# Routed experts in blocks of two halves of 64 slots, with a second accumulator

## The chip, the cores and the metric

The kernel runs on one core of one Trainium2 chip. The metric is the device time of one execution in microseconds (us). The engines are TensorE (PE, with its weight loads shown as PEld), VectorE (DVE), ScalarE (ACT), GpSimd (POOL) and SyncE (SP, which here only issues transfers).

## The reference

One decoder layer over 1024 tokens of width 1024, all in float32: a conditioning vector gives shift, scale and gate; a mixing sub-layer (RWKV-7 heads, stick-breaking attention, causal pooling, one output projection); and a mixture-of-experts sub-layer; then a final RMSNorm. The change lies in the mixture of experts:

```python
scores = sigmoid(hf @ w_router)            # 64 experts, group-limited, top 6 of them per token
# per expert e, over the tokens that chose it:
yb = (silu(xb @ w_gate[e]) * (xb @ w_up[e])) @ w_down[e]     # 1024 -> 256 -> 1024
y[token] += yb * weight_of(token, e)
out = rms_norm(x1 + gate * (routed + shared)) * g_final
```

There are 1024 x 6 = 6144 (token, expert) pairs. The weights of one expert are three matrices of 1 MiB, 3.15 MB together, 201 MB for all 64.

The router of the reference, run on the inputs that it sets up, gives these numbers of tokens for experts 0 to 63:

```
43 113 145 163 196 43 149 135 65 106 101 65 176 68 214 203
66 116 18 49 105 59 96 92 51 257 74 164 72 88 69 59
65 71 157 48 29 79 99 24 54 99 75 76 178 71 77 122
100 57 70 152 50 76 48 107 76 39 105 131 123 103 14 149
```

## The kernel before, in words

The kernel is a sequence of stages, each an `nc.Block()` in which every engine runs its own program, ordered by semaphores.

**The stage "outproj"** (from L1277) multiplies by the output projection, writes the rows of the residual to DRAM (L1304), and writes a tile of zeros over the padding rows of the gathered rows `hpad` and of the accumulator `accd` (L1296).

**The stage "route"** (from L1436) computes the scores, picks the experts, and gives each pair a slot. Each expert gets whole blocks of 128 slots: L1696 counts blocks of an expert with one comparison per multiple of 128. One-hot products on TensorE (L1574) put token number and weight of each slot into the tile `slots`, one column per block; the one-hot tile over blocks has NB = 112 columns per token tile (L1715). VectorE then computes (L1720 to L1734) a table `btab` of four rows per block: the expert, its weight buffer, whether it is new, and the number of blocks. It is turned to one partition by TensorE (L1580) and copied by L1739. On VectorE each instruction of this stage waits for the one ahead of it.

**The stage "experts"** first computes the shared expert (L1896), adds it to the residual in `srows`, eight tiles in `hT`, and stores these rows into `accd`. Then comes a loop over the blocks, four to a round, with these programs:

- SP (L1820, L1823) waits until the down product of four blocks ago has been issued (`down_done`), then fetches gate, up and down weights of the block's expert into one of four buffers (WBUF = 4). The transfer is skipped where the expert is the same as before.
- POOL gathers 128 rows of the block three ahead into `ex_x` (L1862), then takes the block before, waits for its result `y`, scatters it with an add into `accd` (L1870), and waits until that transfer has landed before it goes on.
- PE does for block b, in this order: gate and up product (L1913, 8 contraction steps of 128 columns by 512), transposes of the gathered rows of block b + 1 (L1881), down product of block b - 1 (L1925, 2 halves by 2 steps), and the transposes of the hidden rows of b (L1933).
- ACT does the sigmoid (L1954), half the copy of the transposed rows (L1956) and the copy of the transposed hidden rows (L1961). DVE does the two products of the SwiGLU (L1991, L1993), the other half of the copy (L1995), and the scaling of the result into `y` (L2002).

A float32 matmul is written once in the code and shows as two MATMUL instructions and two weight loads in the trace.

**The stage "final"** loads the eight tiles of `accd`, and computes per tile: sum of squares and root on ACT (L2037, L2038), reciprocal and scaling on DVE (L2050, L2051), a store.

Of the kernel before, what the change touches and what calls it, by code (L numbers as in the profile page):

```python
# [18 lines left out]
F32 = mybir.dt.float32  # L19
I32 = mybir.dt.int32  # L20
# [5 lines left out]
P = 128  # L26
# [49 lines left out]
def build(nc, ins, out, known, stop=None, dump=None):  # L76
# [19 lines left out]
    FD = f["w_exp_gate"].shape[3]  # L96
    FK = FD // P
    NB = (T * TOPK + NE * P) // P
# [23 lines left out]
    accd = nc.dram_tensor("ffn_rows", [T + P, D], F32).ap()  # L122
# [13 lines left out]
    slots = at_ctx(top, "slots", [P, NB + 8, 2], I32)  # L136

    btab = at_ctx(top, "btab", [1, 4, NB + 8], I32)
# [1138 lines left out]
    with ExitStack() as s:  # L1277
# [12 lines left out]
        def _(sp):  # L1290
# [14 lines left out]
            sp.wait_ge(zsaved, 32)  # L1305
# [130 lines left out]
    with ExitStack() as s:  # L1436
# [40 lines left out]
        be = at_ctx(s, "rt_be", [P, 4])  # L1477
        buf_i = at_ctx(s, "rt_buffer_i", [P, 1], I32)
# [42 lines left out]
        def _(pe):  # L1521
# [57 lines left out]
            for x in range(4):  # L1579
                last = nc.tensor.matmul(bank[7][0:1, x * P:(x + 1) * P], be[:, x:x + 1], ident[:], start=True, stop=True,  # L1580
                                        skip_group_check=True)
# [30 lines left out]
        def _(dve):  # L1612
# [82 lines left out]
            for m in range(TT):  # L1695
                v(stt(out=nb_[:], in0=cnt[:], scalar=float(m * P), in1=nb_[:], op0=ALU.is_gt, op1=ALU.add))  # L1696
# [3 lines left out]
            v(ts(cnt[:], pst[:], float(P), None, ALU.mult))  # L1700
# [18 lines left out]

            v(ts(some[:], nb_[:], 0.0, None, ALU.is_gt))  # L1720
            v(ts(nb_[:], pend[:], blk_f[:, 0:1], None, ALU.is_le))
            v(tr(be[:, 0:1], nb_[:], AX.X, ALU.add))
            v(ts(be[:, 0:1], be[:, 0:1], float(NE - 1), None, ALU.min))

            v(tt(nb_[:], nb_[:], some[:], ALU.mult))
            v(tr(be[:, 1:2], nb_[:], AX.X, ALU.add))
            v(nc.vector.tensor_copy(buf_i[:], be[:, 1:2]))
            v(ts(buf_i[:], buf_i[:], WBUF - 1, None, ALU.bitwise_and))
            v(nc.vector.tensor_copy(be[:, 1:2], buf_i[:]))

            v(ts(nb_[:], pst[:], blk_f[:, 0:1], None, ALU.is_equal))
            v(tt(nb_[:], nb_[:], some[:], ALU.mult))
# [346 lines left out]
```

## Time and profile before

| | us |
|---|---|
| median of 3 runs (2234.45 to 2236.66) | 2235.93 |
| the profiled execution | 2224.2 |
| its span | 2222.4 |
| PE busy / DVE busy / ACT busy / POOL busy | 2006.0 / 850.9 / 505.3 / 408.5 |

The span ends 1.8 us short of the execution's time. The profiled execution is 11.7 us shorter than the median of the runs. The loop over expert blocks takes the stretch from about 1188 to about 2174 us. In rows with "busy, mean" the mean of a matmul is its length in a pipeline where each starts before the one ahead has ended; the distance between starts is what counts.

### The profile page before, as it was taken

To read this page: it belongs to the slowest core of one execution; us is meant where nothing else is said; L and a number is where in the kernel's file an instruction comes from. 1 tells how busy PE (TensorE), PEld (TensorE's weight loads), DVE (VectorE), ACT (ScalarE), POOL (GpSimd) and SP (SyncE) were. 2 spreads that over 40 slices of the span, in tenths; PEclk is the share of its full clock that TensorE was granted. 3 is DMA by queue.
4 is the path that set the end of the run, shared out by engine and by line. 5 is a ranking of instruction groups with operands and counts; after the bars stand their busy time and mean duration, and the time that the engine had idled before them with its cause. 6 is when DMAs were issued, how large, how long until landed. Compare 5 with 4: busy or idle time off the path is not lost. (4 is left out here: it accounts for less than half of the span.)

```text
span 2222.4 us, 35242 instructions
## 1 busy us (share of the span) xinstructions
PE 2006.0 (90%) x11206; PEld 1090.5 (49%) x11207; DVE 850.9 (38%) x1498; ACT 505.3 (23%) x940; POOL 408.5 (18%) x619
## 2 busy tenths in 40 slices
PE   6999988988889988997979999999999899999991
PEld 4434343555666566774454444544444444444440
DVE  6743435544455545104864222222222222222222
ACT  3353535133333333006100111111111001111012
POOL 0030202021111101000131222222222222222220
PEclk8899999889999999999999999999999999999995
DMA  9701001100101001403129889899898999989875
GB/s 383 279 1 28 0 0 30 30 1 2 32 3 31 2 2 41 175 0 123 48 86 331 253 254 303 257 349 343 245 277 279 303 319 279 347 277 322 274 199 188
DMA packets 207559, 372.02 MB, mean 167 GB/s; under 512 B 13808, under 2 KB 166768, under 8 KB 196720
## 3 DMA queue, kind: packets, MB, share of 16 engines
q1 hardware_dynamic: 180624, 276.37, 35.1%
q0 software_dynamic: 23616, 85.99, 15.8%
q10 hardware_dynamic: 3232, 8.42, 1.0%
q8 instruction: 64, 1.05, 0.2%
q14 instruction: 23, 0.19, 0.0%
HBM read 356.60 MB, written 64.49 MB: 189 GB/s over the span
## 5 line engine op out<-in xcount | busy, mean ns | idle before, releaser
L1913 PE MATMUL bank<-ex_wgu,ex_xT 128*128 x1280 | 564.2, 594 | 2.7 <-DMA ex_wd<-in_w_exp_down 2.7
L1913 PEld LDWEIGHTS bank<-ex_wgu,ex_xT 128*128 128x128 f32 x1280 | 238.2, 191 | 271.6 <-issue 271.6
L1925 PE MATMUL bank<-ex_wd,ex_hidT 128*128 x648 | 307.0, 618 | 3.3 <-issue 1.6
L1991 DVE TENSOR_TENSOR ex_sig<-ex_sig,bank 128x256 f32<-128x256 f32 x80 | 33.7, 421 | 531.5 <-ACT ex_sig L1954 531.5
L1925 PEld LDWEIGHTS bank<-ex_wd,ex_hidT 128*128 128x128 f32 x648 | 122.1, 199 | 132.1 <-issue 131.9
L1954 ACT ACTIVATE ex_sig<-bank 128x256 f32<-128x256 f32 x80 | 30.7, 384 | 515.1 <-PE bank L1913 515.1
L1858 POOL COPY ex_tok_in<-slots 128x1 int32 x80 | 14.7, 184 | 626.3 <-DMA ffn_rows<-mixed,ex_tok_out 287.9
L1881 PEld LDWEIGHTS bank<-ident,ex_x 128*128 128x128 f32 x648 | 84.6, 192 | 82.5 <-DMA ex_x<-h_rows,ex_tok_in 56.7
L1881 PE MATMUL bank<-ident,ex_x 128*128 128x128 f32 x648 | 90.6, 284 | 35.6 <-DMA ex_x<-h_rows,ex_tok_in 35.4
L1339 PE MATMUL bank<-mixed,wo 128*128 128x512 f32 x256 | 111.2, 593 | 2.2 <-DMA wo<-in_w_out 2.2
L2002 DVE SCALAR_TENSOR_TENSOR mixed<-bank,ex_wt,mixed 128x512 f32<-128x512 f32 x82 | 61.4, 750 | 94.7 <-PE bank L1925 75.9
L1339 PEld LDWEIGHTS bank<-mixed,wo 128*128 128x128 f32 x256 | 80.3, 314 | 33.1 <-DMA wo<-in_w_out 3.1
L1961 ACT ACTIVATE ex_hidT<-bank 128x256 f32<-128x256 f32 x80 | 30.7, 384 | 273.0 <-PE bank L1933 273.0
L1862 POOL DMA_INDIRECT ex_x<-h_rows,ex_tok_in x80 | 80.1, 1001 | 65.6 <-POOL ex_wt L1859 60.9
L2002 DVE SCALAR_TENSOR_TENSOR ex_y<-bank,ex_wt,mixed 128x512 f32<-128x512 f32 x80 | 59.0, 750 | 84.8 <-PE bank L1925 45.4
L649 PE MATMUL bank<-sb_sp,sb_negle 128*128 128x512 f32 (+3 forms) x144 | 67.9, 556 | 8.9 <-DVE sb_sp L583 8.8
L1870 POOL DMA_INDIRECT ffn_rows<-mixed,ex_tok_out x41 | 65.5, 1597 | 42.6 <-POOL ex_tok_out L1866 33.9
L1870 POOL DMA_INDIRECT ffn_rows<-ex_y,ex_tok_out x40 | 63.8, 1594 | 36.5 <-POOL ex_tok_out L1866 25.8
L476 POOL TENSOR_TENSOR sb_run<-sb_sp,ones 128x128 f32<-128x128 f32 x42 | 19.5, 464 | 275.9 <-DVE sb_sp L583 233.5
L1995 DVE COPY ex_xT<-bank 128x512 f32<-128x512 f32 x80 | 54.8, 685 | 35.8 <-PE bank L1881 35.4
L1956 ACT ACTIVATE ex_xT<-bank 128x512 f32<-128x512 f32 x80 | 47.8, 597 | 84.9 <-PE bank L1881 84.9
L591 DVE TENSOR_SCALAR sb_zc<-bank 128x512 f32<-128x512 f32 (+3 forms) x72 | 39.6, 553 | 69.8 <-PE bank L639 69.8
(438 smaller groups left out, 2812.4 us busy)
## 6 DMA issues: line engine op xcount, KB each, us to landing
ex_wgu<-in_w_exp_gate SPq DMA_DIRECT2D x80, 1024.0 KB
ex_wgu<-in_w_exp_up SPq DMA_DIRECT2D x80, 1024.0 KB
ex_wd<-in_w_exp_down SPq DMA_DIRECT2D x80, 1024.0 KB
ada_late<-in_w_ada SPq DMA_DIRECT2D x8, 2048.0 KB, 8.2
wada<-in_w_ada SPq DMA_DIRECT2D x8, 1024.0 KB, 11.0
mixed<-in_x SPq DMA_DIRECT2D x8, 512.0 KB, 7.2
x_transposed<-hT SPq DMA_DIRECT2D x1, 4096.0 KB, 18.3
wo<-in_w_out SPq DMA_DIRECT2D x8, 512.0 KB, 7.1
```

Of the source, the lines that this page charges most:

```text
L591: v(nc.vector.tensor_scalar(zc[st % 2][:, lo:hi], bank[st % 4][:, lo:hi], 30.0, None, ALU.min), f"zc{st}")
L649: last = nc.tensor.matmul(bank[st % 4][:, lo:hi], negge[:], spl[st % 4][:, lo:hi], start=False, stop=True, skip_group_check=True)
L1339: return nc.tensor.matmul(bank[n % 4][:], wo[:, k, j::DK], mixT[:, k, h * HALF:(h + 1) * HALF], start=(k == KORDER[0]), stop=(k == KORDER[ ...
L1862: pool.indirect_dma_start(xb[q3][:], None, hpad, bass.IndirectOffsetOnAxis(ap=tok_in[q3][:], axis=0)).then_inc(x_in[q3], 16)
L1870: pool.indirect_dma_start(accd, bass.IndirectOffsetOnAxis(ap=tok_out[:], axis=0), y[q3 % 2][:], None, compute_op=ALU.add).then_inc(added, 16)
L1881: last = nc.tensor.transpose(bank[k // 4][:, (k % 4) * P:(k % 4 + 1) * P], xb[q][:, k::DK], ident[:])
L1913: last = nc.tensor.matmul(bank[2 + q % 2][:], xbT[q % 2][:, k, :], wgu[:, bass.ds(slot, 1), k, :].rearrange("p b n -> p (b n)"), start=(k ...
L1925: last = nc.tensor.matmul(bank[6 + h][:], hidT[:, k, :], wd[:, bass.ds(slot, 1), k, h * HALF:(h + 1) * HALF] .rearrange("p b n -> p (b n)" ...
L1956: nc.scalar.activation(xbT[q3 % 2][:, 4:8, :].rearrange("p k t -> p (k t)"), bank[1][:], ACT.Copy).then_inc(xbT_s, 1)
L1991: nc.vector.tensor_tensor(sig[:], sig[:], bank[2 + q % 2][:, 0:FD], ALU.mult).then_inc(silu_done, 1)
L1995: nc.vector.tensor_copy(xbT[q3 % 2][:, 0:4, :].rearrange("p k t -> p (k t)"), bank[0][:])\
L2002: nc.vector.scalar_tensor_tensor(out=y[q1 % 2][:, hc], in0=bank[6 + h][:], scalar=wt[q1][:], in1=gate[:, hc], op0=ALU.mult, op1=ALU.mult)\
```

## The change

1. **Halves.** A block is still 128 slots, but made of two halves of 64 slots, a (partitions 0 to 63) and b (64 to 127), and each half has its own expert. Experts get whole halves: HB = 64 stands where 128 stood in the slot computation. NB falls from 112 to 80. In gate-up and down products each step is two matmuls, one for the columns 64 to 127 of the array with the weights of b, one for the columns 0 to 63 with the weights of a.
2. **Copy of b.** The weights of half b are read from a fixed place (`b_gu`, `b_down` in `hT`). ACT copies them there for each block from the fetched buffer: two copies of 128 x 2048 for gate and up and one for down.
3. **Table.** It has nine rows: expert, buffer, new and free for each half, and the number of blocks. "free" is the value of `down_done` from which the buffer of that half may be overwritten: the last block of the expert four back has had its down product.
4. **Fetches.** SP goes through both halves of a block, with a wait on "free" for each; from block 1 on it waits for the shared rows to be stored, as these now lie in the weight buffers 2 and 3.
5. **Second accumulator.** Half b adds into a second set of rows of `accd`. It is filled with zeros in the stage "outproj" (nine more stores of 0.5 MB), and the stage "final" loads it too and adds both.
6. **POOL order.** The scatter of the block before comes first, then the gather three ahead, then the wait for the scatter to land.

```diff
-    NB = (T * TOPK + NE * P) // P
+    HB = P // 2
+    NB = ((T * TOPK + NE * (HB - 1)) // HB + 1) // 2
...
-    accd = nc.dram_tensor("ffn_rows", [T + P, D], F32).ap()
+    accd = nc.dram_tensor("ffn_rows", [2 * (T + P), D], F32).ap()
+    SECOND = T + P
...
+            sp.dma_start(accd[SECOND + T:SECOND + T + P, :], zrow[:]).then_inc(zsaved, 16)
...
+            for i in range(TT):
+                sp.dma_start(accd[SECOND + i * P:SECOND + (i + 1) * P, :], zrow[:]).then_inc(zsaved, 16)
...
-            for m in range(TT):
-                v(stt(out=nb_[:], in0=cnt[:], scalar=float(m * P), in1=nb_[:], op0=ALU.is_gt, op1=ALU.add))
+            for m in range(T // HB):
+                v(stt(out=nb_[:], in0=cnt[:], scalar=float(m * HB), in1=nb_[:], op0=ALU.is_gt, op1=ALU.add))
...
+            v(nc.vector.tensor_tensor_scan(order_[:], ones[:, 0:NE], some[:], 0.0, ALU.mult, ALU.add))
+            for x in range(2):
+                e_, s_, n_, f_ = (be[:, 4 * x + c:4 * x + c + 1] for c in range(4))
+                v(ts(half[:, 0:1], blk_f[:], 2.0, float(x), ALU.mult, ALU.add))
...
+                v(stt(out=nb_[:], in0=order_[:], scalar=half[:, 1:2], in1=pend[:], op0=ALU.is_le, op1=ALU.mult))
+                v(tr(f_, nb_[:], AX.X, ALU.max))
...
+                v(ts(f_, f_, half[:, 2:3], float(DOWN_START), ALU.add, ALU.add))
...
-                        with sp.If(b < n):
-                            e = table(sp, b + 1, 0, NE - 1)
-                            slot = table(sp, b + 1, 1, WBUF - 1)
-                            new = table(sp, b + 1, 2, 1)
-
-                            sp.wait_ge(down_done, b * 2 + 2)
+                        with sp.If(b <= n):
+                            if q == 1:
+                                sp.wait_ge(sh_saved, 16 * TT)
+                            sp.wait_ge(b_copied[0], b + 1)
+                            for x in "ab":
+                                e = table(sp, b + 1, x + "_expert", NE - 1)
+                                slot = table(sp, b + 1, x + "_slot", WBUF - 1)
+                                new = table(sp, b + 1, x + "_new", 1)
+                                free = table(sp, b + 1, x + "_free", DOWN_START + 2 * NB + 4, DOWN_START)
+
+                                sp.wait_ge(down_done, free)
...
+                        with pool.If(b <= n):
+
+                            pool.wait_ge(out_read, b + 1)
+                            pool.wait_ge(y_done, b * 2 + 4)
+                            pool.sem_inc(passed, 1)
+                            pool.indirect_dma_start(accd, bass.IndirectOffsetOnAxis(ap=tok_out[q % 2][:], axis=0),
+                                                    y[q3 % 2][:], None, compute_op=ALU.add).then_inc(added, 16)
...
                             for k in range(DK):
-                                last = nc.tensor.matmul(bank[2 + q % 2][:], xbT[q % 2][:, k, :],
+                                if k % KH == 0:
+                                    pe.wait_ge(b_copied[k // KH], b + (1 if k else 5))
+                                nc.tensor.matmul(bank[2 + q % 2][HB:P, :], xbT[q % 2][:, k, HB:P], b_gu[:, k * GU:(k + 1) * GU],
+                                                 start=(k == 0), stop=(k == DK - 1))
+                                last = nc.tensor.matmul(bank[2 + q % 2][0:HB, :], xbT[q % 2][:, k, 0:HB],
                                                         wgu[:, bass.ds(slot, 1), k, :].rearrange("p b n -> p (b n)"),
                                                         start=(k == 0), stop=(k == DK - 1))
...
+            def copy_gu(slot, h):
+                nc.scalar.activation(b_gu[:, h * KH * GU:(h + 1) * KH * GU],
+                                     wgu[:, bass.ds(slot, 1), h * KH:(h + 1) * KH, :].rearrange("p b k n -> p (b k n)"),
+                                     ACT.Copy).then_inc(b_copied[h], 1)
...
+            act.wait_ge(w_in[0], 96)
+            act.sem_inc(act_passed, 1)
+            slot = table(act, 1, "b_slot", WBUF - 1)
+            copy_gu(slot, 0)
+            copy_gu(slot, 1)
+            copy_down(slot)
...
                             nc.scalar.activation(sig[:], bank[2 + q % 2][:, 0:FD], ACT.Sigmoid).then_inc(sig_done, 1)
+                            act.wait_ge(w_in[q3], i * 96 + (96 if q < 3 else 192))
+                            act.sem_inc(act_passed, 1)
+                            copy_gu(slot, 0)
                             act.wait_ge(rows_done, b + 4)
                             nc.scalar.activation(xbT[q3 % 2][:, 4:8, :].rearrange("p k t -> p (k t)"), bank[1][:],
                                                  ACT.Copy).then_inc(xbT_s, 1)
-                        with act.If(b < n):
+                            copy_gu(slot, 1)
                             act.wait_ge(hidT_done, b + 1)
                             act.wait_ge(down_done, b * 2 + 8)
                             nc.scalar.activation(hidT[:].rearrange("p k t -> p (k t)"), bank[4][:, 0:FK * P],
                                                  ACT.Copy).then_inc(hidT_s, 1)
+                            copy_down(here)
...
+                sp.dma_start(acc2[:, i, :], accd[SECOND + i * P:SECOND + (i + 1) * P, :]).then_inc(a_in[i], 16)
...
+            def add(i):
+                dve.wait_ge(a_in[i], 32)
+                v(nc.vector.tensor_tensor(acc[:, i, :], acc[:, i, :], acc2[:, i, :], ALU.add), f"sum{i}")
```

## Rows read from the trace of the kernel before

**Rows 1.** Costliest groups, L1913 and L1881: line, engine, operation, count | busy, mean ns | idle before.
```profile
L1913 PE MATMUL bank<-ex_wgu,ex_xT 128*128 x1280 | 564.2, 594 | 2.7 <-DMA ex_wd<-in_w_exp_down 2.7
L1881 PE MATMUL bank<-ident,ex_x 128*128 128x128 f32 x648 | 90.6, 284 | 35.6 <-DMA ex_x<-h_rows,ex_tok_in 35.4
```

**Rows 2.** Timeline of one block late in the loop: start us, length us, instructions.
```profile
2145.91 7.03 PE L1913 MATMUL bank<-ex_wgu,ex_xT 128*128 x16
2152.78 1.05 PE L1881 MATMUL bank<-ident,ex_x 128*128 128x128 f32 x8
2153.66 3.60 PE L1925 MATMUL bank<-ex_wd,ex_hidT 128*128 x8
2157.33 7.03 PE L1913 MATMUL bank<-ex_wgu,ex_xT 128*128 x16
```

**Rows 3.** Line L1913: ns min/median/max, first and last start us.
```profile
L1913 PE MATMUL bank<-ex_wgu,ex_xT x1280: 592/592/1217, 1187.7 to 2163.8; 128*128 x183
```

**Rows 4.** Waits from 1150 to 2190 us: us in total, times, longest.
```profile
POOL ex_tok_in L1858 <- DMA ffn_rows<-mixed,ex_tok_out: 287.9, 40, 10.5
POOL ex_tok_in L1858 <- DMA ffn_rows<-ex_y,ex_tok_out: 281.7, 36, 10.4
```

**Rows 5.** Timeline of POOL from one scatter to the next.
```profile
1607.55 1.60 POOL L1870 DMA_INDIRECT ffn_rows<-mixed,ex_tok_out  x1 [0.89 <-POOL ex_tok_out L1866]
...
1617.81 1.59 POOL L1870 DMA_INDIRECT ffn_rows<-ex_y,ex_tok_out  x1 [0.89 <-POOL ex_tok_out L1866]
```

**Rows 6.** DMA queues from 1150 to 2190 us: packets, MB, share of 16 engines.
```profile
q1 hardware_dynamic: 142480, 201.86, 55.4%
q0 software_dynamic: 23616, 85.99, 33.9%
```

**Rows 7.** Stretches of 20 us: busy us of each engine, PEclk, DMA share, GB/s.
```profile
1160.00:1180.00 20.00, 20.00 (x48) 8.80 (x47) 15.11 (x18) 0.00 (x0) 0.00 (x0) 1.00 1.04 401
1480.00:1500.00 20.00, 20.00 (x63) 10.10 (x62) 5.88 (x10) 2.73 (x6) 5.91 (x10) 1.00 1.07 348
2120.00:2140.00 20.00, 16.40 (x40) 7.90 (x39) 3.03 (x5) 1.36 (x3) 4.70 (x6) 0.83 0.91 256
```

**Rows 8.** Timeline of PE in the attention stage.
```profile
143.97 1.02 PE L654 MATMUL bank<-sb_run,sb_negone 128*128 128x512 f32 x2
144.92 1.08 PE L664 MATMUL bank<-sb_att,sb_vtok 128*64 128x512 f32 x4
145.93 1.13 PE L639 MATMUL bank<-sb_q,sb_k 64*128 64x512 f32 x4
```

**Rows 9.** Timeline of PE after a wait for gathered rows.
```profile
2127.06 1.97 PE L1881 MATMUL bank<-ident,ex_x 128*128 128x128 f32 x8 [3.60 <-DMA ex_x<-h_rows,ex_tok_in]
2128.82 5.61 PE L1925 MATMUL bank<-ex_wd,ex_hidT 128*128 x8
```

**Rows 10.** Groups of ACT by line and shape: count | busy us, mean ns | idle before.
```profile
L2037 ACT ACTIVATE fi_scr<-fi_acc 128x1024 f32<-128x1024 f32 x8 | 8.5, 1057 | 2.6 <-DMA fi_acc<-ffn_rows 2.4
```

**Rows 11.** The chain that ended last: start us, us, what.
```profile
2198.15 3.67 DMA fi_acc<-ffn_rows
```

**Rows 12.** Timeline of DVE at the end of the route stage.
```profile
1142.88 0.19 DVE L1720 TENSOR_SCALAR rt_some<-rt_nb 128x64 f32<-128x64 f32 x1
1147.90 0.22 DVE L1733 TENSOR_REDUCE rt_be<-rt_nb 128x1 f32<-128x64 f32 x1
1148.16 0.15 DVE L1734 COPY rt_be<-rt_pend 128x1 f32<-128x1 f32 x1
```

**Rows 13.** Groups of DVE from 1100 to 2222 us: count | busy us, mean ns | idle before.
```profile
L1715 DVE TENSOR_TENSOR rt_block_onehot<-rt_iota_placef,rt_slot_f 128x896 f32<-128x896 f32 x5 | 5.5, 1092 | 0.2
L1982 DVE TENSOR_TENSOR hT<-hT,mixed 128x1024 f32<-128x1024 f32 x8 | 9.8, 1225 | 0.8
L2051 DVE SCALAR_TENSOR_TENSOR fi_acc<-fi_acc,fi_ss,fi_gfin 128x1024 f32<-128x1024 f32 x8 | 10.3, 1285 | 0.3
```

**Rows 14.** The DMA's busy tenths in 40 slices of the span.
```profile
DMA  9701001100101001403129889899898999989875
```

More of the change, by code:

```diff
@@ L1578, in _ @@
             pe.wait_ge(Vq.sem, Vq.at("blocks"))
-            for x in range(4):
-                last = nc.tensor.matmul(bank[7][0:1, x * P:(x + 1) * P], be[:, x:x + 1], ident[:], start=True, stop=True,
-                                        skip_group_check=True)
+            for x in range(len(TABLE)):
+                last = nc.tensor.matmul(bank[(7, 5, 4)[x // 4]][0:1, x % 4 * P:(x % 4 + 1) * P], be[:, x:x + 1], ident[:],
+                                        start=True, stop=True, skip_group_check=True)
             t(last, "table")
@@ L1735, in _ @@
+            v(ts(half[:, 1:2], pend[:, NE - 1:NE], 1.0, None, ALU.add))
+            v(nc.vector.tensor_copy(int2[:, 0:1], half[:, 1:2]))
+            v(ts(int2[:, 0:1], int2[:, 0:1], 1, None, ALU.logical_shift_right))
+            v(nc.vector.tensor_copy(be[:, 8:9], int2[:, 0:1]), "blocks")
             dve.wait_ge(Tq.sem, Tq.at(f"slots{TOPK - 1}"))
             v(ts(slots[:, 1:NB + 1, 0], bank[6][:, 0:NB], pad_f[:, 0:1], None, ALU.add))
+            v(ts(slots[:, 1:NB + 1, 2], bank[6][:, 0:NB], pad2_f[:, 0:1], None, ALU.add))
@@ L1737, in _ @@
+            v(nc.vector.tensor_copy(slots[:, 0, 2:3], pad2_f[:]))
             v(nc.vector.tensor_copy(slots[:, 1:NB + 1, 1].bitcast(F32), bank[6][:, NB:2 * NB]))
             dve.wait_ge(Tq.sem, Tq.at("table"))
-            v(nc.vector.tensor_copy(btab[:], bank[7][0:1, :].rearrange("p (x b) -> p x b", x=4)[:, :, 0:NB + 8]))
+            for x in range(0, len(TABLE), 4):
+                n_ = min(4, len(TABLE) - x)
+                v(nc.vector.tensor_copy(btab[:, x:x + n_, :], bank[(7, 5, 4)[x // 4]][0:1, 0:n_ * P]
+                                        .rearrange("p (x b) -> p x b", x=n_)[:, :, 0:NB + 8]))
@@ L1799, in n_blocks, with table @@
         def n_blocks(eng):
-            return eng.value_load(btab[0:1, 3, 0:1], min_val=1, max_val=NB)
-        def table(eng, row, column, top_):
-            return eng.value_load(btab[0:1, column, bass.ds(row, 1)], min_val=0, max_val=top_)
+            return eng.value_load(btab[0:1, TABLE.index("blocks"), 0:1], min_val=1, max_val=NB)
+        def table(eng, row, column, top_, low_=0):
+            return eng.value_load(btab[0:1, TABLE.index(column), bass.ds(row, 1)], min_val=low_, max_val=top_)
         @block.sync
@@ L1924, in _ @@
                                 for k in range(FK):
-                                    last = nc.tensor.matmul(bank[6 + h][:], hidT[:, k, :],
+                                    nc.tensor.matmul(bank[6 + h][HB:P, :], hidT[:, k, HB:P],
+                                                     b_down[:, k * D + h * HALF:k * D + (h + 1) * HALF],
+                                                     start=(k == 0), stop=(k == FK - 1))
+                                    last = nc.tensor.matmul(bank[6 + h][0:HB, :], hidT[:, k, 0:HB],
                                                             wd[:, bass.ds(slot, 1), k, h * HALF:(h + 1) * HALF]
```

100 lines of the change are left out of this document (61 added, 39 removed).

## The prediction

> **What bounds the kernel now.** I read the costliest groups first. L1913 has 1280 matmuls, 16 for each of 80 blocks, and almost no idle time before it; L1881 waited 35.4 us for gathered rows [rows 1]. The reader is to see that TensorE carries this stage, but not without gaps. The timeline gives the price of a block when nothing is late: from one first matmul of L1913 to the next, 2157.33 - 2145.91 = 11.42 us [rows 2]. The first block starts at 1187.7 [rows 3], the last (the eightieth) at 2157.33, so the 79 periods of the loop take 969.6 us, 12.27 each. At 11.42 they would take 902; 67 us are lost to something.
>
> The waits show what. POOL waited 569.6 us in 76 waits, 7.5 each, for its own scatter to land [rows 4]. Its chain is serial: the issue of a scatter (1.6), the landing (7.5), then copies, the gather and the next scatter's indices, about 3.2, as the distance of 10.26 us between two scatters contains [rows 5] (10.26 is a quick one, with a wait below the mean). 1.6 + 7.5 + 3.2 = 12.3: the loop's mean period is POOL's, and the gathers come late because of it. Behind both stands the DMA: in the loop its queues are busy 55.4% and 33.9% of the time [rows 6], and a full stretch shows a share of 1.07 at 348 GB/s [rows 7]. TensorE, POOL's chain and the DMA are within 10% of each other.
>
> **How many blocks.** From the token counts: whole blocks of 128 give 80, as the trace has. Halves of 64 give 132, so 66 blocks. 16 experts take one half, 33 two, 11 three, 3 four and 1 five. Padding falls from 80 x 128 - 6144 = 4096 slots to 2304.
>
> **TensorE per block.** The matmuls double in number: each full-width pair of instructions becomes two pairs of 64 columns. If these run one after the other, gate-up and down cost twice; if the two column halves of the array work at once, nothing. The attention stage has this case: L664 makes for two heads a product with 128 rows and 64 columns each, into the two halves of a bank. Its 4 instructions of 512 columns take 145.93 - 144.92 = 1.01 us up to the next group; 2 instructions of full width (L654) take 0.95 up to L664 [rows 8]. In turn the four would take 1.9. So the halves overlap, and I take the gate-up and down time as unchanged.
>
> What is not free is the change between shapes. Two instructions of 512 columns take 7.03 / 8 = 0.88 at most [rows 2]; going into L664 it was 0.95 and coming out of it 1.01 [rows 8], so the changes cost 0.07 and 0.13. A block now changes four times (gate-up, transposes, down, transposes), so 2 x 0.2 = 0.4; with the ends of a pipeline modelled only, I take 0.5. The bounds are 0 and 1.0. A block costs 11.92, and 65 periods 775 us.
>
> The Trainium skill, "TensorEngine Tiling (Array Packing)", section "Key Properties", says that a change of tiling mode drains the engine. It speaks against this change, which makes four in each block; by it the 0.5 stands (33 us over the loop), and without it the sum would be 33 us lower.
>
> **POOL.** With the scatter ahead of the gather, copies and gather issue lie within the landing: the chain is 1.6 + 7.5 + some 0.3 = 9.4 us, below 11.92. The longest wait, 10.5, gives 12.4, so it can show now and then. What is moved back is the gather: it now waits for `y` of the block before, some 5 us later in the block, with still more than one period to land. I cost the move at nothing; it takes away the 12.3 us bound. The serial scatter costs at worst the old chain, 65 x 12.3 = 800, which is still under the terms below.
>
> **ACT.** The three copies of 128 x 2048 cost at most 2 x 1.057 each, from the nearest form, 128 x 1024 at 1057 ns [rows 10]; 6.3 us a block. With the 1.4 us it does already that is 7.7 of 11.92: hidden. But they move a deadline: the weights of block b + 1 must now be there a copy (2.1 us) ahead of its first matmul, and ACT waits for them before it makes the transposed rows.
>
> **The DMA and the ring of four buffers.** The weights took 0.554 x 1040 = 576 us of share, 9.0 per expert; at the full share of 1.06 that is 8.5 (1.04 and 1.07 in the two fullest stretches of [rows 7]; I take 1.06). The 164 gathers and scatters took 0.339 x 1040 = 353, 2.15 each, 2.03 at full share [rows 6, 7]. After: 64 x 8.5 + 136 x 2.03 = 820 us, against TensorE's 775. So the DMA passes TensorE. It isn't even either: experts 0 to 16 take 43 halves (21.5 blocks, TensorE 256 us, DMA 17 x 8.5 + 21.5 x 4.06 = 232), the other 47 take 89 halves (TensorE 530, DMA 580).
>
> The ring makes it worse. A buffer comes free after the down product of the last block of the expert four back, just before a new gate-up product starts. I listed for experts 4 to 63 the distance from the last block of the expert four back to their own first one: 2 blocks in 5 cases, 3 in 24, 4 or 5 in 31. The transfer takes 8.5 and lands about 3.67 - 1.5 = 2.2 later (0.5 MB at 348 GB/s is 1.5 of the 3.67 us in [rows 11]).
> - Distance 2: free at the moment when the block itself should start, so it waits 8.5 + 2.2 + 2.1 = 12.8 us. TensorE then runs at a lower clock for a while: after a wait of 3.60 us the transposes took 1.97 for 1.05 and the down product 5.61 for 3.60 [rows 2, 9], with 0.83 granted in that stretch [rows 7], 2.8 us more. 5 x 15.6 = 78 us.
> - Distance 3: one period more, and two gathers or scatters (4.06) in between: 8.5 + 4.06 + 2.2 + 2.1 - 11.92 = 4.9 us at most, 0 if the rows' transfers fall elsewhere. I take 2.5, near the middle, since a wait also gives the next transfer time. 24 x 2.5 = 60.
> - Distance 4 or 5: nothing.
>
> 65 periods: 775 + 78 + 60 = 913, against 969.6: a gain of 57 us.
>
> The skill's "DMA: Bandwidth & Descriptors", section "Where 436 GB/s comes from", states a limit of about 358 GB/s to the memory of a core. This trace doesn't agree: 401 GB/s in the stretch from 1160 to 1180 [rows 7]. By the page an expert's 3.15 MB would take 8.8 us, 29 of them 9 us more in all.
>
> **What is added outside the loop.**
> - Route: VectorE does 14 small instructions from L1720 to L1734 in 1148.31 - 1142.88 = 5.4 us, 0.39 each, the last ones 0.26 apart [rows 12]. The new code has 50, all on the path to the table. 36 more at 0.26 is 9.4 (at 0.39, 14); eight more comparisons 2.1; the one-hot tiles of 80 columns for 112 give back 6 x 0.3 = 1.8 [rows 13]. Three table copies for one: 0.5. Sum +10 (6 to 16).
> - Start of the loop: ACT makes three copies, 6.3 us, ahead of the first transposed rows. +6 (0 to 15, as block 1 is now fetched only after the shared rows are stored).
> - Zeros: 4.7 MB more in a stage in which the DMA is idle for 50 us and more (slices 17 and 18 are 4 and 0) [rows 14]. 0.
> - Final: eight additions of 128 x 1024, 1.225 each, on a chain where DVE has 0.3 us of idle time in all [rows 13]: +10. The second set of tiles, 4.2 MB at 348 GB/s, is 12 us; it lies beside the additions, so 10 to 14.
>
> **Sum.** Profiled execution 2224.2 - 969.6 + 913 + 10 + 6 + 10 = 2193.6. The median of the runs stands 11.7 above the profiled execution: 2205.
>
> **Rivals.**
> - *The ring starves TensorE (slower).* Every expert at distance 3 waits the full 4.9 and TensorE's clock falls after each wait as after the long ones, 2.8 us more: 24 x 7.7 = 185, the loop 1038, and the time 2205 + 125 = 2330; at half of that clock term 2297. It decides from 3.8 us per case on, where the loop passes 969.6 - 26. For it: the last two thirds of the experts need more of the DMA than of TensorE, and the clock fell after a wait of 3.6 us. Against: 31 of 60 experts are at distance 4 or 5, and the rows' transfers shrink by 17%.
> - *The ring does not matter.* The buffers are refilled in time and only the DMA's total counts: 256 + 580 = 836 less about 4 for the last block, 832. Time 2205 - 81 = 2124. For it: the queue share above 1 shows that transfers pack well. Against: 5 cases whose transfer can't begin before the block should.
> - *The column halves run in turn.* 10.3 us more per block, 66 x 10.3 = 680: 2890. The attention rows speak against it plainly.
> - *Halves don't save blocks.* Only if the counts were others; with the counts above 66 is fixed.
>
> **How the numbers follow.** Forecast 0.55 (own range 2165 to 2245), starved ring 0.22 (2245 to 2330), ring without effect 0.19 (2090 to 2165), the halves in turn 0.01, the rest 0.03 somewhere else. A change of 0.2% is 4.5 us, about what a measurement of this kernel can tell. Faster takes the second rival and nine tenths of the forecast, 0.19 + 0.52, and a little of the rest: 0.73. Same 0.05, slower 0.22. The range, 2120 to 2280, leaves out the far half of both rivals.
>
> **What would show each step.** Sixty-six blocks: L1913's group has 66 x 32 = 2112 matmuls. Halves at once: a gate-up product still spans about 7 us; 14 would end the argument. POOL no longer the pace: its wait for the scatter is no longer followed by a wait of L1881 for `ex_x`. The ring: waits of ACT, or of TensorE, for the DMA of `ex_wd` or `ex_wgu`, some 12.8 us at five places and a few us at up to 24, most of them after the first third; granted clock below 1 around them. A DMA share near 1.05 through the last two thirds. If instead all waits are gone and the period is 12, the ring term is wrong; if the waits sum to over 230 us, the first rival holds. The forecast fails as a whole if the periods without a wait are longer than 12.5 us.

## The result, and the profile after

The changed kernel takes 2278.4 us (median of 4 runs, 2275.3 to 2282.1), the kernel before beside it 2236.3 (4 runs). The ratio is 1.0187 with a 95% interval of 1.0165 to 1.0208: 1.9% slower. The forecast was 2205 and faster; its sign is wrong, though the time lies in the range. The profiled execution of the changed kernel took 2277.1 us, 52.9 more than that of before.

The page of the changed kernel: the span, the granted clock and the DMA share in 40 slices, and the memory traffic.

```profile
span 2275.3 us, 39093 instructions
PEclk8999999899999999999988999978999788998896
DMA  9701002001001004213057899858798657987867
HBM read 523.32 MB, written 61.87 MB: 257 GB/s over the span
```

The loop fills the second half of these slices. There the DMA share is not at the full level that the forecast had for the last two thirds, but swings between 5 and 9, and the clock dips to 7 and 8. The waits below say why: fetches begin late, and between them the DMA stands still.

The costliest groups from 1180 us on (the last line from 2213 us on): line, engine, operation, count | busy us, mean ns | idle before and what ended it.

```profile
L1957 PE MATMUL bank<-hT,ex_xT 128*64 128x512 f32 x1056 | 503.9, 633 | 186.3 <-ACT ex_xT L2026 168.2 <-ACT ex_xT L2011 18.1
L1959 PE MATMUL bank<-ex_wgu,ex_xT 128*64 x1056 | 502.8, 632 | 0.0
L1997 ACT ACTIVATE hT<-ex_wgu 128x2048 f32 x134 | 255.3, 1906 | 246.0 <-DMA ex_wd<-in_w_exp_down 246.0
L1924 PE MATMUL bank<-ident,ex_x 128*128 128x128 f32 x536 | 77.8, 288 | 0.0
L1901 POOL DMA_INDIRECT ffn_rows<-mixed,ex_tok_out x34 | 54.4, 1599 | 421.8 <-DVE mixed L2073 390.3 <-issue 31.5
L2124 DVE TENSOR_TENSOR fi_acc<-fi_acc 128x1024 f32<-128x1024 f32 x8 | 9.8, 1225 | 22.2 <-DMA fi_acc<-ffn_rows 22.0
```

Beside [rows 1] the reader sees three things. There are 2112 gate-up matmuls for 66 blocks, as forecast. The transposes (L1924) no longer wait for gathered rows (35.4 us before, 0.0 now), and POOL waits for VectorE's result, not for its own scatter [rows 4]: POOL's chain is off the path. In their place the gate-up product waits 168 us for ACT (plus 18 before the first block), and ACT, in its copy of half b's weights, 246 us for the DMA (43 of them before the first block). The stall changed its owner.

An undisturbed block in the timeline (start us, length us, engine, line, operation):

```profile
1274.62 0.64 PE L1957 MATMUL bank<-hT,ex_xT 128*64 128x512 f32 x1
1281.11 0.59 PE L1957 MATMUL bank<-hT,ex_xT 128*64 128x512 f32 x1
1281.64 1.16 PE L1924 MATMUL bank<-ident,ex_x 128*128 128x128 f32 x8
1282.73 0.64 PE L1972 MATMUL bank<-hT,ex_hidT 128*64 128x512 f32 x1
1285.79 0.59 PE L1972 MATMUL bank<-hT,ex_hidT 128*64 128x512 f32 x1
1286.75 0.64 PE L1957 MATMUL bank<-hT,ex_xT 128*64 128x512 f32 x1
1286.76 0.64 PE L1959 MATMUL bank<-ex_wgu,ex_xT 128*64 x1
1287.23 0.59 PE L1957 MATMUL bank<-hT,ex_xT 128*64 128x512 f32 x1
1287.24 0.59 PE L1959 MATMUL bank<-ex_wgu,ex_xT 128*64 x1
```

The period is 1286.75 - 1274.62 = 12.13 us. L1957 and L1959 start 0.01 us apart, and the pairs follow each other every 0.43 us within the product: the column halves do work at once. The first step of the product is 0.48 and the one out of it, to the transposes, 0.53 (1281.64 - 1281.11). The gate-up product takes 7.02 (6.87 in [rows 2]), the transposes 1.09 (0.88), down product and last transposes 4.02 (3.67). Together a block costs 0.7 more than the 11.42 of before, not 0.5.

**Where the 52.9 us are.** The first gate-up product starts at 1211.4 (1187.7 in [rows 3]): +23.7. From there to the start of the last one at 2206.7 pass 995.3 us (969.6 before): +25.7. The rest, from there to the end of the span, 68.6 us instead of 65.1, is +3.5.

The 65 periods of the loop, read from the starts of ACT's sigmoid (L2021), are 12.12 us in 49 cases and longer in 16. 65 x 12.12 = 788; the 16 long ones add 204; the first product, at low clock, 2.6 more. The "distance" of an expert is the number of blocks from the last block of the expert four places back, whose slot it takes, to its own first block. By the expert that a block brings in:

| blocks | distance to the slot's last block | extra us each | sum |
|---|---|---|---|
| 23, 24, 41, 43, 44 | 2 | 19.2 to 21.1 | 100 |
| 59 | 3, two new experts in one block | 19.8 | 20 |
| 26, 27, 35, 37, 40, 46, 52, 55, 57, 64 | 3 | 6.4 to 9.0, once 13.3 | 85 |
| the other blocks with a distance of 3 | 3, after a wait just before | 0 (0.1 once) | 0 |

A gap at distance 2 (block 23) in the timeline of the changed kernel:

```profile
1493.04 0.59 SPq L1861 DMA_DIRECT2D ex_wgu<-in_w_exp_gate  x1
1494.21 1.60 POOL L1901 DMA_INDIRECT ffn_rows<-mixed,ex_tok_out  x1 [8.32 <-DVE mixed L2073]
1497.03 1.00 POOL L1912 DMA_INDIRECT ex_x<-h_rows,ex_tok_in  x1 [0.79 <-POOL ex_wt L1909]
1508.51 1.91 ACT L1997 ACTIVATE hT<-ex_wgu 128x2048 f32 x1 [20.16 <-DMA ex_wd<-in_w_exp_down]
1510.33 0.58 ACT L2026 ACTIVATE ex_xT<-bank 128x512 f32<-128x512 f32 x1
1511.14 1.11 PE L1957 MATMUL bank<-hT,ex_xT 128*64 128x512 f32 x1 [18.11 <-ACT ex_xT L2026]
1512.04 1.06 PE L1957 MATMUL bank<-hT,ex_xT 128*64 128x512 f32 x1
1517.02 0.59 PE L1957 MATMUL bank<-hT,ex_xT 128*64 128x512 f32 x1
1517.45 0.59 PE L1957 MATMUL bank<-hT,ex_xT 128*64 128x512 f32 x1
```

Read it downwards. SP issues the fetch right after the down product that frees the slot. POOL's scatter and gather start into the same time. The weights are there after 15.5 us, ACT copies and passes the transposed rows (2.63 us), and TensorE, idle for 18.11 us, issues the matmuls of L1957 0.9 to 0.85 us apart until 1517, not 0.43: the granted clock from 1511 to 1517 is 0.51, the lower of the two levels, which costs 2.9 us. Two stretches of the same gap, with the busy us of PE, PEld, DVE, ACT and POOL, then the granted clock, the DMA share and the GB/s:

```profile
1493.00:1508.50 15.50, 0.03 (x1) 0.00 (x0) 0.40 (x1) 0.00 (x0) 3.03 (x5) 0.61 0.95 329
1508.50:1523.00 14.50, 11.86 (x44) 5.46 (x46) 1.40 (x3) 6.65 (x6) 0.00 (x0) 0.71 0.00 0
```

While TensorE waits the DMA is nearly full (0.95), and while TensorE works on this block the DMA does nothing (0.00): SP issues its next fetch at 1526.22, after waiting for the next down product. Transfer and product take turns.

The same at distance 3 (block 35): the fetch goes out one block earlier, so most of it is hidden.

```profile
1682.42 0.61 SPq L1861 DMA_DIRECT2D ex_wgu<-in_w_exp_gate  x1
1697.49 1.91 ACT L1997 ACTIVATE hT<-ex_wgu 128x2048 f32 x1 [7.64 <-DMA ex_wd<-in_w_exp_down]
1700.12 1.11 PE L1957 MATMUL bank<-hT,ex_xT 128*64 128x512 f32 x1 [5.58 <-ACT ex_xT L2026]
1701.02 1.06 PE L1957 MATMUL bank<-hT,ex_xT 128*64 128x512 f32 x1
```

15.1 us + 2.6 from issue to first matmul, less a period of 12.1, is 5.6, the idle time shown; the clock, granted at 0.54 from 1700 to 1705, adds 2.3, which makes the block 7.9 us longer.

The start of the loop, from the finished table to the first product:

```profile
1158.48 1.33 DVE L1769 CAST btab<-bank 1x352 int32<-1x352 f32 x3 [2.95 <-PE bank L1590]
1166.22 14.92 SPq L1864 DMA_DIRECT2D ex_wd<-in_w_exp_down  x1
1170.46 24.37 ACTq L1994 DMA_DIRECT2D ffn_rows<-ex_wgu  x8
1185.30 0.60 SPq L1861 DMA_DIRECT2D ex_wgu<-in_w_exp_gate  x1
1205.19 3.71 ACT L1997 ACTIVATE hT<-ex_wgu 128x2048 f32 x2 [42.82 <-DMA ex_wd<-in_w_exp_down]
```

The table is ready at 1159.8, 8.3 us later than before. Block 0 now needs two experts. SP is held for 14.92 us in the issue of the first one's down weights, and so begins the second at 1185.30; it has landed by 1205.19, and three copies follow. The kernel before had the same hold, for a reason that no run tests, but its block 0 needed only the first expert:

```profile
1157.31 15.77 SPq L1823 DMA_DIRECT2D ex_wd<-in_w_exp_down  x1
```

The first product starts 15.4 us beyond the table's 8.3.

### The profile page after: what moved, and what is told of

It is laid out like the page before. It is cut to its first block and busy times, and to the rows that moved or that the text cites. A ratio compares the mean times of both kernels' runs of the same rounds, so it can differ in the third digit from the quotient of the medians.

```text
span 2275.3 us, 39093 instructions
## 1 busy us (share of the span) xinstructions
PE 1903.6 (84%) x12332; PEld 954.9 (42%) x12333; DVE 823.9 (36%) x1485; ACT 840.2 (37%) x1100; POOL 355.2 (16%) x549
## 5 line engine op out<-in xcount | busy, mean ns | idle before, releaser
L1957 PE MATMUL bank<-hT,ex_xT 128*64 128x512 f32 x1056 | 503.9, 633 | 186.3 <-ACT ex_xT L2026 168.2
L1959 PE MATMUL bank<-ex_wgu,ex_xT 128*64 x1056 | 502.8, 632 | 0.0
L1997 ACT ACTIVATE hT<-ex_wgu 128x2048 f32 x134 | 255.3, 1906 | 246.0 <-DMA ex_wd<-in_w_exp_down 246.0
L1957 PEld LDWEIGHTS bank<-hT,ex_xT 128*64 128x64 f32 x1056 | 147.9, 146 | 467.2 <-issue 290.2
L1972 PE MATMUL bank<-hT,ex_hidT 128*64 128x512 f32 x536 | 244.3, 598 | 2.5 <-ACT hT L2002 2.5
L1975 PE MATMUL bank<-ex_wd,ex_hidT 128*64 x536 | 244.3, 598 | 0.0
L2021 ACT ACTIVATE ex_sig<-bank 128x256 f32<-128x256 f32 x66 | 25.3, 383 | 333.1 <-PE bank L1959 333.1
L1959 PEld LDWEIGHTS bank<-ex_wgu,ex_xT 128*64 128x64 f32 x1056 | 147.7, 145 | 0.0
L2002 ACT ACTIVATE hT<-ex_wd 128x2048 f32 x67 | 127.5, 1903 | 0.0
L1972 PEld LDWEIGHTS bank<-hT,ex_hidT 128*64 128x64 f32 x536 | 67.9, 136 | 124.8 <-issue 116.8
L1924 PEld LDWEIGHTS bank<-ident,ex_x 128*128 128x128 f32 x536 | 65.3, 195 | 54.0 <-issue 54.0
L1924 PE MATMUL bank<-ident,ex_x 128*128 128x128 f32 x536 | 77.8, 288 | 0.0
L1975 PEld LDWEIGHTS bank<-ex_wd,ex_hidT 128*64 128x64 f32 x536 | 67.9, 136 | 0.0
```

Source lines behind the costliest of these rows:

```text
L1924: last = nc.tensor.transpose(bank[k // 4][:, (k % 4) * P:(k % 4 + 1) * P], xb[q][:, k::DK], ident[:])
L1957: nc.tensor.matmul(bank[2 + q % 2][HB:P, :], xbT[q % 2][:, k, HB:P], b_gu[:, k * GU:(k + 1) * GU], start=(k == 0), stop=(k == DK - 1))
L1959: last = nc.tensor.matmul(bank[2 + q % 2][0:HB, :], xbT[q % 2][:, k, 0:HB], wgu[:, bass.ds(slot, 1), k, :].rearrange("p b n -> p (b n)"), ...
L1972: nc.tensor.matmul(bank[6 + h][HB:P, :], hidT[:, k, HB:P], b_down[:, k * D + h * HALF:k * D + (h + 1) * HALF], start=(k == 0), stop=(k == ...
L1975: last = nc.tensor.matmul(bank[6 + h][0:HB, :], hidT[:, k, 0:HB], wd[:, bass.ds(slot, 1), k, h * HALF:(h + 1) * HALF] .rearrange("p b n -> ...
L1997: nc.scalar.activation(b_gu[:, h * KH * GU:(h + 1) * KH * GU], wgu[:, bass.ds(slot, 1), h * KH:(h + 1) * KH, :].rearrange("p b k n -> p (b ...
```

## The experiments

The ratios are against the kernel before, run on the same chip. Undisturbed periods and extra time are counted as above.

**1. Before, with the new POOL order alone.**

```diff
+  pool.indirect_dma_start(accd, ... tok_out[q % 2] ... y[q3 % 2] ...).then_inc(added, 16)   # scatter first
   pool.wait_ge(rows_done, b + 2)
...
-  pool.indirect_dma_start(accd, ... tok_out ... y[q3 % 2] ...).then_inc(added, 16)           # behind the gather
   pool.wait_ge(added, b * 16 + 16)
```

> The kernel before with one part of the change alone: POOL scatters the block before first, then gathers, then waits for the scatter. If POOL's serial chain (1.6 + 7.5 + 3.2 = 12.3 us) set the period of 12.27 us, the period falls to the 11.42 of an undisturbed block, and the time by up to 67 us, to about 2175. If the DMA's share was the limit in the second half of that loop, the waits for gathered rows stay and the time is 2220 or more.

Measured: 2160.5 us (2154.3 to 2166.9), ratio 0.971 (0.966 to 0.976). The timeline of ACT's sigmoid and POOL in this kernel:

```profile
1607.27 0.38 ACT L1956 ACTIVATE ex_sig<-bank 128x256 f32<-128x256 f32 x1 [6.40 <-PE bank L1915]
1613.17 1.60 POOL L1860 DMA_INDIRECT ffn_rows<-mixed,ex_tok_out  x1 [7.63 <-DVE mixed L2004]
1618.68 0.38 ACT L1956 ACTIVATE ex_sig<-bank 128x256 f32<-128x256 f32 x1 [6.41 <-PE bank L1915]
1624.57 1.59 POOL L1860 DMA_INDIRECT ffn_rows<-ex_y,ex_tok_out  x1 [7.59 <-DVE ex_y L2004]
```

The period is 11.41, TensorE's own; the 79 periods take 909 us in place of 968. So POOL's serial chain was what held the kernel before, as the prediction read it from [rows 4, 5]; with the same bytes in a shorter loop, the DMA's share was not. One of the six edits, alone, makes the kernel 3% faster.

**2. The changed kernel with the old POOL order.**

```diff
-  scatter; copies and gather; wait for the scatter
+  copies and gather; scatter; wait for the scatter
```

> The changed kernel with the order of before on POOL: gather, scatter, wait for it to land. Everything else as changed. Theory of the buffer ring (each long gap is the latency of one fetch that may start only once the down product of the expert four back is done): POOL is not what the gaps wait for, so the time stays within 20 us of the changed kernel's 2278; only the short periods of 12.12 us can grow to POOL's 12.3. If the new order costs something in the changed kernel (scatter and gather now fall right into a late fetch), the time falls by 10 us or more.

Measured: 2274.5 us (2267.9 to 2278.0), ratio 1.0205 (1.016 to 1.026), the same as the changed kernel. Undisturbed periods stay 12.12, and the long ones stand at the same blocks (one more, 17.7). The old chain costs nothing here, though it is not shorter: from scatter to scatter, less POOL's wait for the result, it takes 12.05 us in the mean (median 12.4). That it falls behind a little and catches up in the long blocks, with its gathers three blocks ahead, fits these numbers but was not tested.

**3. Earlier release, first try.** Gate and up are fetched when the gate-up product of the slot's last block is done, the down weights when its down product is.

```diff
-  e, slot, new, free loaded; sp.wait_ge(down_done, free); gate, up, down
+  e, slot, new, gfree loaded; sp.wait_ge(gu_done, gfree); gate, up
+  e, slot, new, free loaded again; sp.wait_ge(down_done, free); down
```

> The changed kernel, but gate and up weights are fetched as soon as the gate-up product of the expert four back is done (one block period less some 4 us earlier), and only the down weights wait for its down product; ACT waits for each part by itself. Ring theory: the seven gaps of about 19 us shrink to 7 to 10, the nine of about 8 us vanish, and the loop's 65 periods go from 993 to about 850 to 870, the time to about 2145. Rival, the DMA as a whole is too slow for the 201 MB: the bytes are the same, the loop stays within 20 us.

Measured: 2405.9 us, ratio 1.080 (1.075 to 1.085). A miss. Many periods are now about 20 us, from block 3 on. SP's timeline tells why:

```profile
1360.10 0.63 SPq L1864 DMA_DIRECT2D ex_wgu<-in_w_exp_gate  x1
1375.35 0.61 SPq L1864 DMA_DIRECT2D ex_wgu<-in_w_exp_gate  x1
1396.17 0.65 SPq L1864 DMA_DIRECT2D ex_wgu<-in_w_exp_gate  x1
```

From the fetch of one block to that of the next SP needs 15.3 and 20.8 us, with 16 table loads in a block for 8, and it hardly waits for TensorE: 5.2 us over the loop, where it waited 257 in the changed kernel. What had been a free engine became the bound. Run 6, which differs by the branches alone, settles that this was the reason.

**4. Only experts 0 to 3 are fetched** (all later fetches are skipped by their condition, so the weights of the other experts are not the right ones).

```diff
+  new = new * (block < 3.5)
```

> The changed kernel with the weights of the first four experts fetched and no others: every later fetch is skipped and its buffer used as it is, which leaves out part of the computation. All waits of the ring stay, the transfers are gone. Both theories of the weights (ring latency, DMA throughput) expect all 65 periods at 12.12 us, 788 in all, and a time near 2070. If part of the gaps comes from TensorE's column shapes, its clock, ACT's copies or the table, it stays here.

Measured: 2098.9 us (one run). All periods are 12.1 but the five at distance 2, which are 18.8, 17.6, 17.6, 18.4 and 17.6: 30 us extra instead of 204. So 174 of the 204 us go with the bytes of the weights. About 6 us of each distance-2 block stay without bytes: 3.60 us of wait, the way through SP, a skipped transfer and ACT, and 1.7 to 2.9 us of low clock (0.50 granted from 1493.7 to 1499):

```profile
1491.15 1.91 ACT L1999 ACTIVATE hT<-ex_wgu 128x2048 f32 x1 [5.66 <-DMA ex_wd<-in_w_exp_down]
1493.78 1.11 PE L1959 MATMUL bank<-hT,ex_xT 128*64 128x512 f32 x1 [3.60 <-ACT ex_xT L2028]
```

**5. Branches in SP.** Nothing is loaded or issued for a half without a new expert.

```diff
+  with sp.If(new > 0):  e, slot, free; wait; three transfers without a condition
+  with sp.If(new < 1):  sp.sem_inc(w_in[q], 48)
```

> The changed kernel, but SP first loads only whether a half needs a new expert; it loads the expert, the slot and the free count, waits, and issues the three transfers only where it does, and otherwise raises the semaphore itself. The bytes and the order of the transfers stay. Theory A (the gaps are the time from the freed slot to the landed weights, set by the transfer): 2255 to 2278 us, the five blocks at distance 2 stay 18 to 21 us longer and the nine others 7 to 9 us longer; only the start of the loop may gain a few us. Theory B (SP's eight table loads and six issues of a block, some 11 to 12 us of a block's 12.1, bring it to the fetches late): at least the nine gaps of distance 3 shrink below 4 us and the time is 2190 to 2225 us. The split kernel, where doubled loads made nearly every block 20 us long, speaks for B; that SP issued the fetch at 1493.04 right after the down product ended speaks for A. I take 2245.

Measured: 2271.1 us (2268.8 to 2279.7), ratio 1.017 (1.011 to 1.024). Theory A: the gaps stand where they were, 198 us in all for 204. SP's program is not the cause in the changed kernel. The page of this run shows a side effect:

```profile
HBM read 303.12 MB, written 61.87 MB: 161 GB/s over the span
```

In the changed kernel this line has 220 MB more, though the queues' packets are the same 285 MB in both. 70 of 134 halves are skipped, at 3.15 MB each: 220 MB. So skipped transfers are counted as reads there; at most 7 us (204 - 198, with their table loads) belong to them.

**6. Earlier release with branches**, runs 3 and 5 together.

```diff
+  with sp.If(new > 0):  e, slot, gfree; sp.wait_ge(gu_done, gfree); gate, up
+  with sp.If(new > 0):  e, slot, free; sp.wait_ge(down_done, free); down
```

> The split kernel again, with the branches of the run before: gate and up of a new expert are fetched once the gate-up product of its slot's last block is done, the down weights once its down product is done, and SP's loads for halves without a new expert fall from eight to two. If the ring's delay is from the late release of the slot (the down product comes about 6 us after the gate-up product) and SP's program was what spoiled the first split kernel, the distance-2 gaps fall from 20 to about 10 us and most distance-3 gaps go: 2278 less some 110 gives 2170 us (2140 to 2200). If SP's loads still set the pace where new experts come one after the other (an expert costs it eight loads and three issues, some 12 us), periods of 15 to 20 us are seen there and the time is 2230 to 2300 us.

Measured: 2158.6 us (2151.9 to 2162.1), ratio 0.966 (0.960 to 0.972): 5% faster than the changed kernel. The extra time falls from 204 to 87 us. With the branches alone (run 5) it was 198, so the late release of the slot was the cause of 111 us, over half of the extra time; the 87 that stay are open until run 9. The first try failed by SP's own program. The ratio can't be told from that of run 1 (0.971, 0.966 to 0.976): the whole change, mended, stands where the swap of two issues alone had brought the kernel.

**7 and 8. Other orders of the experts.** Position j holds expert (a j + k) mod 64; blocks, bytes and the loop's instructions stay.

```diff
+  perm = (a * iota + k) & 63      # one-hot tiles for ranks and slots built with perm
+  e = (a * e + k) & 63            # expert number of a half, in the table
```

> The changed kernel with the experts taken in another order: position j of the table holds expert (35 j + 35) mod 64; tokens, blocks, bytes and instructions of the loop stay, the route gets 12 to 14 vector operations more (about 10 us). In this order hardly any large expert stands where four experts fit into two blocks. If the gaps come from the order of the experts in the ring: the five gaps of distance 2 become one or two and the loop is 75 to 110 us shorter, 2180 to 2215 us. If they come from the share of the DMA (throughput of 63 experts, the same bytes): 2280 to 2295 us, the same as the adverse order.

> The same with expert (33 j + 63) mod 64 at position j, an order in which small experts stand together more often (more blocks whose slot is freed only two blocks ahead). Ring order theory: 20 to 40 us longer than the changed kernel with its 10 us of route, 2305 to 2330 us, and 90 to 130 us longer than the order of the run before. Throughput theory: 2280 to 2295 us, like the other order.

Measured: 2204.3 us (2201.3 to 2210.1) with one case at distance 2, and 2321.7 (2318.4 to 2329.0) with seven; ratios 0.986 (0.980 to 0.992) and 1.039 (1.033 to 1.046). Same program, same bytes, 117 us apart. In the first only one period is above 30 us, in the second seven are, at just the seven blocks of distance 2; the extra time is 126 and 251 us. The DMA's total is ruled out as the main term, as it is the same in both; the distance in the ring decides. A short distance also means that new experts stand close together, so that the DMA has more to move there. These two runs don't separate this from the late release; run 6, in the order of the changed kernel, does.

**9. Early release, branches and the good order**, run 6 with the edit of run 7.

```diff
+  perm = (35 * iota + 35) & 63
```

> The split fetch with branches and the order (35 j + 35) mod 64 together. Ring theory: the split left 92 us of gaps in 13 periods, the better order alone took about 85 of 205 away; together some 30 to 45 us of gaps stay, plus 8 us of route: 2158 - 55 + 8 = 2111 us (2095 to 2130). If the remaining gaps of the split kernel come from something else than slots that are freed late (an issue of SP, a transfer of the rows), the order changes nothing and the time is 2160 to 2170 us.

Measured: 2144.4 us (2142.9 to 2145.6), ratio 0.9605 (0.957 to 0.964), the lowest ratio of all, though its interval overlaps that of run 6, and 33 us above my 2111: 70 us of extra time stay, not 30 to 45. The timeline of a block in this kernel that brings two experts, and the stretch around it (columns as above):

```profile
1338.95 0.61 SPq L1876 DMA_DIRECT2D ex_wgu<-in_w_exp_gate  x1
1343.61 1.20 SPq L1876 DMA_DIRECT2D ex_wgu<-in_w_exp_gate  x1
1360.73 1.91 ACT L2024 ACTIVATE hT<-ex_wgu 128x2048 f32 x1 [7.43 <-DMA ex_wgu<-in_w_exp_up]
1339.00:1361.00 22.00, 18.91 (x92) 7.20 (x88) 5.89 (x10) 7.30 (x8) 4.93 (x9) 1.00 1.07 339
```

Two experts and four transfers of rows are 2 x 8.5 + 2 x 4.06 = 25 us of DMA by the forecast's own prices, against 24.2 for two blocks of TensorE. The DMA share around it is 1.07 at 339 GB/s; over the loop it is 0.94 (1215 to 2110 us), in the changed kernel 0.81 (1211 to 2213 us). With the slots free in time, what is left here looks like throughput where new experts stand close together; no edit tested that by itself.

**10. A quarter of the rows.** Each gather and scatter of the loop moves 32 rows instead of 128.

```diff
-  accd ... ap=tok_out[q % 2][:] ... y[q3 % 2][:]       xb[q3][:] ... ap=tok_in[q3][:]
+  accd ... ap=tok_out[q % 2][0:32] ... y[q3 % 2][0:32]  xb[q3][0:32] ... ap=tok_in[q3][0:32]
```

> The changed kernel in which each gather and scatter of the loop moves 32 rows instead of 128, so most rows of the output are not the reference's; instructions, weights, waits and order stay. If the 15.4 us from issue to landing of a new expert hold the block's own gather and scatter (about 4 us of the DMA), three quarters of that go: distance-2 blocks stay 17 instead of 20 us longer, distance-3 blocks 3 instead of 8, the time is 2278 - 5 x 3 - 10 x 5 - 5 = 2208 us (2190 to 2230). If a lone transfer of 1 KB packets is that slow by itself, the gaps stay and the time is 2270 to 2280 us.

Measured: 2217.9 us (9 runs, 2214.1 to 2223.9), ratio 0.994 (0.992 to 0.997). The same distance-3 block as above:

```profile
1682.87 0.61 SPq L1861 DMA_DIRECT2D ex_wgu<-in_w_exp_gate  x1
1695.12 1.91 ACT L1997 ACTIVATE hT<-ex_wgu 128x2048 f32 x1 [4.81 <-DMA ex_wd<-in_w_exp_down]
1697.74 0.64 PE L1957 MATMUL bank<-hT,ex_xT 128*64 128x512 f32 x1 [2.76 <-ACT ex_xT L2026]
1698.22 0.59 PE L1957 MATMUL bank<-hT,ex_xT 128*64 128x512 f32 x1
```

The fetch takes 12.25 us instead of 15.07, TensorE waits 2.76 instead of 5.58, and after this shorter wait its clock stays up (the next matmul 0.48 later, not 0.90; granted 1.00 from 1697.7 to 1703). The block is 2.9 us longer than an undisturbed one instead of 7.9. So 2.8 us of this fetch belong to three quarters of the rows, near the 3.0 of the forecast's prices. The blocks at distance 2 are 16.5 to 17.9 us longer, 17 as expected; the extra time is 149 us in all. The clock does not always stay up: of the eight waits from 2.47 to 2.95 us in this run it stays up after four and falls after the other four, at 1.7 us each, so some of these blocks are 4.3 to 4.8 us longer.

**11. Run 6 with the old POOL order.**

```diff
-  scatter; copies and gather
+  copies and gather; scatter
```

> The split fetch with branches, but with POOL's old order (gather ahead of the scatter). In the changed kernel the order was worth nothing, hidden behind the gaps of the ring. With the gaps mostly gone POOL's old chain of about 12.3 us a block stands against a TensorE period of 12.1: if it was hidden only by the gaps, periods of 12.3 to 12.7 appear and the time is 2165 to 2185 us against 2158.6; if smaller transfers (a sixth fewer scatters in the loop, each behind less traffic) have shortened the chain itself, 2155 to 2162 us.

Measured: 2158.5 us (2154.6 to 2166.9), ratio 0.968 (0.964 to 0.972), the same as run 6; undisturbed periods are 12.1. The order of POOL is worth 66 us where a block takes 11.4 and nothing where it takes 12.1, with 204 or with 87 us of long blocks. The chain had not become shorter, as the second half of the expectation has it: counted as in run 2 it takes 12.34 us in the mean.

## Why the prediction was wrong, step by step

- **What bounds the kernel before.** Right; run 1 shows it. What the prediction did not draw from it is that the gain of 57 us that it forecast for the loop is about what this one edit gives alone (968 - 909 = 59). Fourteen blocks fewer, the purpose of the other edits, then had to carry all of the ring's cost.
- **66 blocks, halves at once.** Both right, the size a little low. The change of shapes costs 0.70 a block, taken as 0.5, bound 1.0: 788 for 775, +13. The Trainium skill's rule that a change of tiling mode drains the engine ("TensorEngine Tiling (Array Packing)", "Key Properties") fits this trace: the gate-up product's growth of 0.15 is the 0.05 of its first step and the 0.10 of the step to the transposes, where the shape changes; the transposes grow by 0.21 and the rest by 0.35.
- **POOL.** Right, and hidden either way (runs 2 and 11). The old chain's 12.3 stands too (12.05 and 12.34 there); that it costs nothing beside a period of 12.12 was not foreseen.
- **The ring, distance 2.** Five cases, as listed, but 20 us each for 15.6: 100 for 78. The failing step is the transfer, 8.5 + 2.2 = 10.7 forecast, 15.0 to 15.5 measured. The prediction let the block's own gather and scatter (4.06) lie between the fetch and its landing only at distance 3; they do so at distance 2 too. With them it is 14.8. Run 10 shows the mechanism. The copy and the transposed rows took 2.6 for 2.1, the clock 1.5 to 2.9 for 2.8 (by its rows 2.9).
- **The ring, distance 3.** This is the step that failed and turned the sign: the forecast gain was 31 us, and this term alone is 45 over. The working gave 4.9 us at most; the row shows 5.58. I took 2.5, "near the middle, since a wait also gives the next transfer time", and left out the fall of the clock. Measured: 7.9 us in a clean case, 6.4 to 13.3 in ten blocks and 19.8 where two experts came at once, 105 in all for 60. The argument of the wait was true for the rest, which cost nothing: in this kernel a case costs all or nothing, not a middle. The rival had the price right (7.7) and the count wrong (24 cases; 11 blocks paid).
- Ring in all: 204 for 138. Loop 995 for 913.
- **Outside the loop.** Up to the finished table +8.3 (forecast 10); start +15.4 (6, and just beyond its bound of 15: the second expert of block 0 and SP held in an issue); final +3.5 (10, as the additions of 9.8 us run beside the loads). Sum 27 for 26: this sum came out right by luck, as the start was 9 too low and the final stage 6 too high. The zeros left no clear trace: the route stage begins 1.6 us later, and the output projection ahead of it, the same code, took 119.1 us in the kernel before and 120.7 in run 1.
- **Profiled execution and median.** The forecast by the profiled execution was 2193.6, measured 2277.1: 83.5, of which the loop is 82. I then added 11.7 for the median; in the changed kernel the two are 1.3 apart, which hides some of the miss. That the time still lies in the range, 2 us below its upper end, is luck of this kind.
- **The chances.** The rival "the ring starves TensorE" is what happened, by its place and by its limit (loop above 943.6), at about half of its full price: the ring is 66 us over the forecast, for 125. The other 16 of the loop's 82 are the period and the first product. By its other sign, waits of over 230 us, it is not reached: TensorE waits 168 us in the loop, ACT 203. It had 0.22. Its mechanism needed no new fact: every number stood in the working of the distance-3 case.

## What to carry to other kernels

Where buffers form a ring, work out each late case to the end (transfer with all that shares it, landing, copy, clock) and count it in full or at zero; in the changed kernel the middle of the range was the one value that no case had. Before a bundle of edits is made, time the small ones alone: here a swap of two issues gave 3% and the restructuring lost it again. With its slots released by the product that last reads each part it came back to the same 3% (0.966 for 0.971, not to be told apart). And when steps are added to the engine that issues the transfers, sum its own program: with all its loads in every half the early release was 8% slower than the kernel before, with loads only where an expert is fetched 3% faster.

## What the runs showed of the hardware that I had not expected

- Conditional transfers that are skipped cost little time here (at most 7 us over 66 blocks with the loads around them), but the profile counts their bytes as read: 523 against 303 MB. That line must not be read as traffic here.
- SP's program of 16 table loads and six issues took 15.3 and 20.8 us in two blocks of run 3.
- In the changed kernel TensorE's clock was at its lower level after each of the 17 waits of 4.9 to 18.1 us before a gate-up product, at a cost of 1.4 to 2.9 us each. In run 4 it fell after each wait of 3.6 us. Of the eight waits of 2.5 to 3.0 us in run 10 it fell after four and not after the other four (2.54, 2.62, 2.76 and 2.80 us), so the length of the wait alone does not decide it there.
- The fetch of one expert at distance 2, with a gather and a scatter of 128 rows beside it, took 15.0 to 15.5 us from issue to copy, with 32 rows each (run 10) 12.0 to 12.4.
